# Encoder block with experts: weight conversions in even pieces, routing weights applied before the sum

### Which function is being tuned?

```python
def reference(x, c, ...):                      # x (8, 4096, 1024) float32, DEPTH = 1
    shift1, scale1, gate1, shift2, scale2, gate2 = split(silu(c) @ w_ada + b_ada, 6)
    h = rmsnorm(x, norm1_g) * (1 + scale1) + shift1
    zg, z, xbc, dt = split(h @ w_in + b_in)    # 4640 columns
    y_a = gmlp_mixer(zg, ...)                  # gelu, layernorm, 128x128 mixing per head, rmsnorm
    y_b = ssd_mixer(z, xbc, dt, ...)           # conv of width 5, SSD scan in both directions, 16 heads x 64
    x = x + gate1 * (concat([y_a, y_b]) @ w_out)
    h = rmsnorm(x, norm2_g) * (1 + scale2) + shift2
    x = x + gate2 * hier_moe(h, ...)
    return rmsnorm(x, final_g)

def hier_moe(h, w_rg, b_rg, w_re, b_re, w1, w3, w2):
    # top-1 of 4 groups, then top-2 of its 8 experts; comb holds 2 nonzero weights per token
    for e in range(32):
        a = silu(t @ w1[e]) * (t @ w3[e])      # 1024 -> 256
        out = out + comb[:, e:e + 1] * (a @ w2[e])
```

### What was edited?

The conversions are cut into pieces of 1 MB (`w_in` parts in two, experts in three), and issued at an even count per chunk: 62 pieces in the first loop and 50 in the second, in place of 22 and 18 whole jobs. Where a chunk issues two pieces, the second has the first as its mark. The list holds the token and its weight, 8 bytes per entry instead of 4; it is read back in one gather and `WSL` holds a weight for each row of a tile. `t_Y` multiplies by it as it evicts, so that the combine adds the two rows by TensorE with the identity and adds x once on VectorE. The weights and rows of the first tiles are issued in a new order.

```diff
-    tok_d = dsc("tok_s", [32 * CAP, 1], F32)
+    tok_d = dsc("tok_s", [32 * CAP, 2], F32)
...
-    jobs = [("z", k) for k in range(8)] + [("e", n) for n in range(32)]
+    jobs = [("z", k, i) for k in range(8) for i in range(2)] + [("e", n, i) for n in range(32) for i in range(3)]
...
-            dma("pool", lambda e: e.dma_start(out=wc_d[n * 128:(n + 1) * 128, 0:4096], in_=w13p[n * 128:(n + 1) * 128, :]),
-                ("wcc", n % 4), writes=[("wcd", n, 0)], nbytes=2 << 20, after=[mark])
-            dma("pool", lambda e: e.dma_start(out=wc_d[n * 128:(n + 1) * 128, 4096:6144], in_=w2p[n * 128:(n + 1) * 128, :]),
-                ("wcd", n % 4), writes=[("wcd", n, 1)], nbytes=(1 << 20) + 1, after=[mark])
+            q = slice(i * 2048, (i + 1) * 2048)
+            dma("pool", lambda e: e.dma_start(out=wc_d[r, q], in_=w13p[r, q] if i < 2 else w2p[r, :]),
+                ("wcc", n % 4, i), writes=[("wcd", n, i)], nbytes=(1 << 20) + 1, after=[mark])
...
-            if nd * 22 // NCH != (nd + 1) * 22 // NCH:
+            for i in range((nd + 1) * 62 // NCH - nd * 62 // NCH):
                 wjob(P.ops[-1])
...
                 dma("pool", lambda e, q=q, i=i: e.indirect_dma_start(out=tok_d[:, :], out_offset=IOA(ap=idx_all[:, c0 + q, i:i + 1], axis=0),
-                                                                    in_=tokv[:, c0 + q:c0 + q + 1], in_offset=None),
-                    ("hsc", q, i), reads=[(idx_all, c0, i), c2t, "tok0"], writes=[("tok", c0 + q, i)], nbytes=1 << 14)
+                                                                    in_=w_all[:, c0 + q, i, :], in_offset=None),
+                    ("hsc", q, i), reads=[(idx_all, c0, i), (w_all, c0), (w_all, "tok"), ("tok0", 0), ("tok0", 1)], writes=[("tok", c0 + q, i)], nbytes=1 << 14)
...
-        if c * 18 // (NCH - 4) != (c + 1) * 18 // (NCH - 4):
+        for i in range((c + 1) * 50 // (NCH - 3) - c * 50 // (NCH - 3)):
             wjob(P.ops[-1])
...
+    op("dve", lambda e: e.tensor_copy(out=WSL[:], in_=vt_.ap()[:, 128:128 + NTL]), writes=[vt_, WSL], dur=0.28)
...
-        op("dve", lambda e: e.tensor_tensor(out=y_[:], in0=v.ap(), in1=gate2_bc[:], op=ALU.mult), reads=[gate2_bc], writes=[v, y_], dur=1.22)
+        op("dve", lambda e: e.scalar_tensor_tensor(out=y_[:], in0=v.ap(), scalar=WSL[:, t:t + 1], in1=gate2_bc[:], op0=ALU.mult, op1=ALU.mult),
+           reads=[gate2_bc, WSL], writes=[v, y_], dur=1.28)
...
+    t_w(0)
+    t_w(1)
+    for n in range(NSTR):
+        t_h(n)
+        if n + 2 < NSTR:
+            t_w(n + 2)
...
-            for k in range(2):
-                op("dve", lambda e, y_=y_, x_=x_, k=k, c=c: e.scalar_tensor_tensor(out=x_[:], in0=y_[:, k, :], scalar=w_all[:, c, k:k + 1], in1=x_[:],
-                                                                                   op0=ALU.mult, op1=ALU.add),
-                   reads=[(y_, k), x_, (w_all, NCH - 1 if c == NCH - 1 else c // 4 * 4)], writes=[x_], dur=1.28)
+            v = P.ps(2, "C")
+
+            def mmk(e, v=v, y_=y_):
+                for n in range(2):
+                    for k in range(2):
+                        ins = e.matmul(v.ap(n, 1), lhsT=ident_bf, rhs=y_[:, k, n * 512:(n + 1) * 512], start=(k == 0), stop=(k == 1))
+                return ins
+            op("pe", mmk, reads=[(y_, 0), (y_, 1), cbf], writes=[v], dur=1.1)
+            op("dve", lambda e, v=v, x_=x_: e.tensor_tensor(out=x_[:], in0=v.ap(), in1=x_[:], op=ALU.add), reads=[x_], writes=[v, x_], dur=1.22)
```

More of the change, by code:

```diff
@@ L543, in build_nc @@
     dec_F = P.sbuf("dec_F", [128, NCH, 16], F32)
-    w_all = P.sbuf("w_all", [128, NCH, 2], F32)
+    w_all = P.sbuf("w_all", [128, NCH, 2, 2], F32)
+    WSL = P.sbuf("WSL", [128, NTL], F32)
     idx_all = P.sbuf("idx_all", [128, NCH, 2], I32)
@@ L554, in build_nc @@
     P.classes = {"P": [0, 1, 2, 3], "R": [0, 1, 2, 3], "Y": [4, 5, 6, 7], "G": [0, 1, 2, 3], "S": [4, 5, 6, 7],
-                 "T": [0, 1], "H": [2, 3], "Y2": [4, 5, 6, 7]}
+                 "T": [0, 1], "H": [2, 3], "Y2": [4, 5, 6, 7], "C": [0, 1, 2, 3, 4, 5, 6, 7]}
     def ld(eng, dst, src, name, nbytes=65536):
@@ L665, in build_nc @@
            reads=[cf, dsk_t], writes=[Ddiag], dur=0.39)
-    op("dve", lambda e: e.memset(carry[:].rearrange("p h d -> p (h d)"), 1048576.0), writes=[carry], dur=0.6)
-    dma("sp", lambda e: e.dma_start(out=tok_d.rearrange("(p n) o -> p (n o)", p=128), in_=carry[:].rearrange("p h d -> p (h d)")[:, 0:32 * CAP // 128]),
-        "tok0", reads=[carry], writes=["tok0"], nbytes=1 << 19)
+    tokz = [carry[:].rearrange("p h d -> p (h d)"), acc[:]]
+    for i in range(2):
+        op("dve", lambda e, i=i: e.memset(tokz[i], 1048576.0), writes=[(carry, acc)[i]], dur=0.6)
+    for i in range(2):
+        dma("sp", lambda e, i=i: e.dma_start(out=tok_d.rearrange("(i p n) o -> i p (n o)", i=2, p=128)[i], in_=tokz[i]),
+            ("tok0", i), reads=[(carry, acc)[i]], writes=[("tok0", i)], nbytes=1 << 19)
     cnt = {"x": 0, "cb": 0}
@@ L987, in wjob @@
             return
-        kind, n = jobs.pop(0)
+        kind, n, i = jobs.pop(0)
+        r = slice(n * 128, (n + 1) * 128)
         if kind == "z":
-            dma("pool", lambda e: e.dma_start(out=wz_d[n * 128:(n + 1) * 128, :], in_=w_in[n * 128:(n + 1) * 128, 0:3072]),
-                ("wzc", n), writes=[("wzd", n)], nbytes=(2 << 20) + 1, after=[mark])
-        else:
-            dma("pool", lambda e: e.dma_start(out=wc_d[n * 128:(n + 1) * 128, 0:4096], in_=w13p[n * 128:(n + 1) * 128, :]),
-                ("wcc", n % 4), writes=[("wcd", n, 0)], nbytes=2 << 20, after=[mark])
-            dma("pool", lambda e: e.dma_start(out=wc_d[n * 128:(n + 1) * 128, 4096:6144], in_=w2p[n * 128:(n + 1) * 128, :]),
-                ("wcd", n % 4), writes=[("wcd", n, 1)], nbytes=(1 << 20) + 1, after=[mark])
+            q = slice(i * 1536, (i + 1) * 1536)
+            dma("pool", lambda e: e.dma_start(out=wz_d[r, q], in_=w_in[r, q]), ("wzc", n % 4, i), writes=[("wzd", n, i)], nbytes=(1 << 20) + 1, after=[mark])
+        else:
+            q = slice(i * 2048, (i + 1) * 2048)
+            dma("pool", lambda e: e.dma_start(out=wc_d[r, q], in_=w13p[r, q] if i < 2 else w2p[r, :]),
+                ("wcc", n % 4, i), writes=[("wcd", n, i)], nbytes=(1 << 20) + 1, after=[mark])
     front(NT - 1)
@@ L1078, in build_nc @@
         dma("sp", lambda e, k=k: e.dma_start(out=wz[:, k, :], in_=wz_d[k * 128:(k + 1) * 128, :]), ("wzl", k % 4),
-            reads=[("wzd", k)], writes=[(wz, k)], nbytes=3 << 18)
+            reads=[("wzd", k, 0), ("wzd", k, 1)], writes=[(wz, k)], nbytes=3 << 18)
     hload(0)
@@ L1121, in build_nc @@
     op("dve", lambda e: e.memset(runc[:], 0.0), writes=[runc], dur=0.1)
+    for i in range(2):
+        op("dve", lambda e, i=i: e.tensor_copy(out=w_all[:, :, i, 0], in_=tokv), reads=[c2t], writes=[(w_all, "tok")], dur=0.2)
     WZ = [(wz, k) for k in range(8)]
@@ L1334, in router @@
         d(lambda e: e.scalar_tensor_tensor(out=t1(3), in0=t1(0), scalar=1.0, in1=t1(3), op0=ALU.add, op1=ALU.mult), [0, 3], [3])
-        d(lambda e: e.reciprocal(out=w_all[:, c0:c0 + n, 0], in_=t1(3)), [3], [(w_all, c0)])
-        d(lambda e: e.tensor_tensor(out=w_all[:, c0:c0 + n, 1], in0=w_all[:, c0:c0 + n, 0], in1=t1(0), op=ALU.mult), [(w_all, c0), 0], [(w_all, c0)])
+        d(lambda e: e.reciprocal(out=w_all[:, c0:c0 + n, 0, 1], in_=t1(3)), [3], [(w_all, c0)])
+        d(lambda e: e.tensor_tensor(out=w_all[:, c0:c0 + n, 1, 1], in0=w_all[:, c0:c0 + n, 0, 1], in1=t1(0), op=ALU.mult), [(w_all, c0), 0], [(w_all, c0)])
         d(lambda e: e.tensor_tensor(out=runc2(0), in0=runc[:], in1=ebase, op=ALU.add), [runc, c2t], [(rb, 1)])
@@ L1385, in build_nc @@
     et, etp, br, rw, sk = [carve(1) for i in range(5)]
-    dg, tokt = carve(128), carve(TSL)
+    dg, tokt = carve(128), carve(2 * TSL)
     nti = carve(32).bitcast(I32)
@@ L1392, in build_nc @@
     dk(lambda e: e.memset(ms[:, 0:1024], 0.0), [], NAMES, xw=WO, dur=0.5)
-    dk(lambda e: e.memset(tokt, 1048576.0), [], ["tokt"])
+    dk(lambda e: e.memset(tokt, 1048576.0), [], ["tokt"], dur=0.4)
     dk(lambda e: e.tensor_scalar(out=nti, in0=runc[:], scalar1=float(TSL - 1), scalar2=None, op0=ALU.add), [], ["nt"], [runc])
@@ L1437, in build_nc, with mmt @@
     vt_ = P.ps(1, "S")
-    op("pe", lambda e: e.matmul(vt_.ap()[:, 0:NTL], lhsT=tokt[0:NTL, :], rhs=ident_f[0:NTL, 0:NTL], start=True, stop=True),
-       reads=[(wout3, "tokt"), cf], writes=[vt_], dur=0.6)
+    tok2 = tokt[0:NTL, :].rearrange("p (n o) -> p o n", o=2)
+    def mmt(e):
+        for i in range(2):
+            ins = e.matmul(vt_.ap()[:, i * 128:i * 128 + NTL], lhsT=tok2[:, i, :], rhs=ident_f[0:NTL, 0:NTL], start=True, stop=True)
+        return ins
+    op("pe", mmt, reads=[(wout3, "tokt"), cf], writes=[vt_], dur=1.2)
     op("dve", lambda e: e.tensor_copy(out=IDXT[:], in_=vt_.ap()[:, 0:NTL]), writes=[vt_, IDXT], dur=0.28)
```

(11 more changed lines are left out.)

### What did one profiled run look like?

The page is one execution under the profiler, slowest core; times in us unless marked ns, Lnnn a source line. Parts: engine busy times, 40 slices in busy tenths (PEclk is TensorE's granted clock), DMA queues, the critical chain, the costliest instruction groups (busy, mean ns, idle before and its releaser), DMA issues.

```text
span 2598.8 us, 33363 instructions; the slowest of 8 cores (2578.4 to 2598.8 us)
## 1 busy us (share of the span) xinstructions
PE 1696.9 (65%) x9933; PEld 830.7 (32%) x10115; DVE 1494.4 (58%) x3108; ACT 1022.3 (39%) x1612; POOL 400.6 (15%) x433
## 2 busy tenths in 40 slices
PE   0587767888784787855784757677753477888400
PEld 0343333443342343422331323233331244444200
DVE  2456737774573587654674645567576244444597
ACT  4254544564462454433342423434341233333221
POOL 0000000000000000102010010101011444445462
PEclk9898888899997898878886878888876699999755
DMA  8447886355788644467448464573720668878598
GB/s 219 124 139 193 187 171 179 125 152 132 153 205 164 174 132 123 65 129 68 115 68 112 102 69 95 65 132 77 126 68 29 222 233 278 273 258 267 164 292 277
DMA packets 183073, 400.01 MB, mean 154 GB/s; under 512 B 75858, under 2 KB 88278, under 8 KB 173426
## 3 DMA queue, kind: packets, MB, share of 16 engines
q1 hardware_dynamic: 141650, 250.52, 31.6%
q0 software_dynamic: 41248, 147.36, 30.2%
HBM read 451.87 MB, written 166.77 MB: 238 GB/s over the span
## 4 chain that ended last, share of the span: by engine, by line
PE 37%; DMA 26%; issue 13%; DVE 13%; ACT 8%; SPq 1%; POOL 1%; DVEq 1%; another core or an unknown queue 0%; ACTq 0%; POOLq 0%
DMA yv<-y_s 9%; PE PS L1133 8%; PE PS L1255 7%; PE PS L1492 5%; PE PS L724 4%; DMA y_s<-yt 3%; PE PS L831 3%; DMA wt<-wc_s,IDXW 2%; PE PS L1518 2%; PE PS L1152 2%; DMA xin<-x 2%; PE PS L882 1%; PE PS L883 1%; DMA wo_s<-wob 1%; DMA convw_t<-convw 1%
## 5 line engine op out<-in xcount | busy, mean ns | idle before, releaser
L1133 PE MATMUL PS<-wz,hTc 128*128 128x512 bf16 x1505 | 397.2, 409 | 59.4 <-ACT gu L1160 43.5
L1255 PE MATMUL PS<-wout,yT 128*128 128x512 bf16 x1004 | 264.8, 427 | 147.8 <-DVE rtn L449 135.2
L1133 PEld LDWEIGHTS PS<-wz,hTc 128*128 128x128 bf16 x1536 | 155.6, 104 | 264.1 <-issue 120.3
L1255 PEld LDWEIGHTS PS<-wout,yT 128*128 128x128 bf16 x1024 | 107.9, 107 | 303.2 <-issue 212.9
L1492 PE MATMUL PS<-wt,hsT 128*128 128x512 bf16 x732 | 183.4, 392 | 21.3 <-DMA wt<-wc_s,IDXW 18.5
L1269 ACT ACTIVATE h2T<-PS 128x1024 bf16<-128x1024 bf16 x32 | 32.7, 1023 | 361.0 <-PE PS L1152 361.0
L724 PE MATMUL PS<-hT,winx 128*128 128x512 bf16 x751 | 168.1, 380 | 9.6 <-ACT pre L727 7.9
L1349 POOL DMA_INDIRECT tok_s<-c2t,idx_all x64 | 72.2, 1127 | 546.9 <-DVE lgt L1278 307.5
L1522 DVE TENSOR_TENSOR yst<-PS,gate_bc 128x1024 bf16<-128x1024 f32 x95 | 116.1, 1224 | 51.3 <-PE PS L1518 31.2
L1233 DVE TENSOR_TENSOR yv<-yv,ytm 128x1024 f32<-128x1024 f32 x31 | 37.9, 1223 | 182.9 <-DMA yv<-y_s 182.9
L993 POOL DMA_DIRECT2D wc_s<-w13p x32 | 17.0, 531 | 804.1 <-DVE lgt L1278 203.4
(11 more groups left out here) (299 smaller groups left out, 3455.0 us busy)
## 6 DMA issues: line engine op xcount, KB each, us to landing
wc_s<-w13p POOLq DMA_DIRECT2D x32, 1024.0 KB, 13.8
ys_s<-yst SPq DMA_DIRECT2D x95, 256.0 KB
xin<-x SPq DMA_DIRECT2D x32, 512.0 KB, 5.5
xin<-w_ada SPq DMA_DIRECT2D x32, 512.0 KB, 7.3
y_s<-yt SPq DMA_DIRECT2D x32, 512.0 KB
wc_s<-w2p POOLq DMA_DIRECT2D x32, 512.0 KB, 18.6
xr<-x SPq DMA_DIRECT2D x32, 512.0 KB
yv<-y_s SPq DMA_DIRECT2D x32, 512.0 KB, 9.4
```

The lines of the kernel that those rows point to most:

```text
L1133: e.matmul(v.ap(n, 1), lhsT=hT_[:, k, :], rhs=wz[:, k, c0:c0 + 512], start=(k == 0), stop=False)
L1255: ins = e.matmul(vo.ap(n, 1), lhsT=yt_[:, kc, :], rhs=wout3[:, kc, n * 512:(n + 1) * 512], start=(kc == 0), stop=(kc == 15))
```

### What were the times without the change?

| | |
|---|---|
| profiled execution, slowest core | 2598.8 us (all cores 2578.4 to 2598.8) |
| busy over the span | PE 65%, DVE 58%, ACT 39%, POOL 15% |
| chain that ended last | PE 37%, DMA 26%, issue 13%, DVE 13%, ACT 8% |
| of that, by wait | DMA yv<-y_s 9%, DMA y_s<-yt 3%, DMA wt<-wc_s 2% |
| y load, issue to landing, 1150 to 1930 us | 3.4 least, 10.8 median, 39.2 most |
| transfers from 1354 to 1394 us (experts converted: issues at 1354.12 and 1376.48) | software queue 84.4% of 16 engines, all queues 53 GB/s |
| transfers from 2455 to 2598 us | 274 GB/s, hardware queue 49.1%, software queue 36.1% |

### What happened to the run time?

New time over old: 0.9629, so faster.

The changed kernel took 2520.0 us (median of 4 runs, 2505.17 to 2546.14) against 2608.74 us for the kernel before (2598.89 to 2618.89). The ratio is 0.9629, 95% interval 0.9564 to 0.9694. That is 89 us by the medians and 97 us by the ratio (0.0371 x 2608.74). On some runs the cores of one die show a lower clock; ratios and comparisons leave these runs out.

The account below looks back on a forecast made before the run. Bound by late loads in the loop over 32 chunks and by transfers in the combine. Gains of 100, 25, 8 and 3 us, less 3 for the scatter, gave 2603 - 133 = 2470; plus 10 for collisions, 2480 us, range 2420 to 2555.

Parts of the forecast that it names:

- 100 us for the conversions in even pieces: Second loop, load of yv: waits of 183 us fall to 80 us, a gain of 100 us.
- 80 us of waits left: Second loop: 5 us of waiting behind a piece in perhaps half of the 32 chunks, 80 us in place of 183.
- a possible cost of 3 us: Stretch from 1930 to 2017 us: the scatter, which now waits for the weights too, may cost 3 us.
- one price of a conversion: Second loop: two experts hold the transfer engines for about 40 us, one piece for about 6.7 us, wherever issued.
- The forecast's case for a slower kernel: Second loop: each of 32 loads meets two pieces and costs 11 us, ending near 2650 us; slower by over 1%: 0.04.
- 33 us of other gains: Outside the yv wait: stores of y 25 us, combine 8, first tiles 3, less 3 for the scatter.
- a load to meet one piece in half of the chunks: Second loop: 6.7 us plus some 3.5 of the load's own, less 5.3 of slack, is 5 us of waiting.
- 25 us off this loop's waits for its stores of y: Backward (first) loop: waits for its stores of y, 78 us or 3% of the chain, give 25 us.
- 43 us less work on VectorE would bring 8 us: Combine: VectorE loses 43 us of work, but transfers are busy for 0.82 of 158 us; gain 8 us.
- 3 had been put on their new first order: Tiles: the order of the first tiles may bring 3 us.

### Why the forecast of the gain was nearly right, and what it missed

The forecast was 2480 us, 123 us under the first median of before, with 2420 to 2555 as its range. The time was 2520.0 us, inside the range; the gain was 89 to 97 us.

**The main cause.** The second loop, which runs forward over the 32 chunks, waited less for its load of y, for two reasons: the weight conversions went out as even pieces of 1 MB in place of whole experts of 3 MB (alone 50 us of the loop), and the list of routed tokens was scattered with 8 bytes an entry, token and weight, in place of 4 (alone 29 us; both together 93). VectorE's wait fell from 158 to 60 us (medians of the 8 cores) and the loop from 1061 to 958 us, 102 of the 120 us by which the median core became shorter. In eight profiles (before, after, and six variants) the loop follows that wait: 1061 us at 158, 1032 at 126.5, 1019 at 121, 1011 at 112, 984 at 83, 968 at 70, 958 at 60, 910 at 12.6, that is 1.04 us of loop for 1 us of wait between the ends ((1061 - 910) / (158.4 - 12.6)). Nothing else in the loop is needed to explain its length; its commonest product took a mean of 409 ns before and 410 after, on the slowest cores.

**The gain of the loop: size right, reason half right.** The forecast said 100 us for the conversions in even pieces, and 80 us of waits left. With the pieces alone the loop took 1011 us, a gain of 50 us, and 112 us of waits stayed. With the list of 8 bytes alone it took 1032 us, a gain of 29 us. With both it took 968 us, 93 us less, and in the changed kernel 958 us. So the forecast of the loop came out at its size by luck: about half of it was made by a part of the change for which it had only a possible cost of 3 us. These loops come from three sets of runs; by whole times, each against the kernel before beside it, the pieces alone gained 55 us, the list alone 57 to 74 (two runs), and both 133.

The step that failed is that one price of a conversion holds everywhere. It was read from a stall of 34.17 us on a load issued at 1355.02 us, put down to two experts: about 40 us for the two, 6.7 us for a piece, and one piece at most ahead of a load. But that stall stood behind a block of scatters with entries of 4 bytes, where the full transfer engines moved 28 GB/s, and for its first 16 us only one expert had been issued, since the second waited for a scatter to land. Behind the next block one expert alone cost 27.29 us. Behind an ordinary conversion, at 1436 us, the engines moved 146 GB/s, and the load there, issued 11 us later than the conversion, cost 5.13 us. Over all cores an expert landed after a median of 31.6 us behind a block of scatters and of 15.9 us elsewhere (53 and 73 landings in the trace). Two causes were counted as one. With the pieces alone a piece landed after 13 to 17 us behind a block and 7 us elsewhere, near the 6.7 us by luck; of the waits that stayed, 85 us stood behind the scatters and 27 elsewhere. The pieces cut the waits away from the scatters, 55.5 to 27.3 us, and those behind them from 105 to 85; the list alone cut those behind them to 70.

The forecast's case for a slower kernel has a wrong sum: 350 us of waits in place of 183, less its 33 us of other gains, end near 2737 us (2603 + 167 - 33) and not 2650. It didn't come: 60 us of waits stayed.

**Spacing, not size.** With the small pieces of a job issued together at the old marks, and all else as changed but for four pieces more in this loop, it took 1019 us and waited 121 us, near the 1032 and 126.5 us of whole conversions with the same list. So a smaller piece brings little; issuing it at another time, each behind the last, brings up to 61 us. Of these, 35 are shown on one chip: with even marks and the second piece of a chunk not held for the first, the loop took 984 us.

**What is left of the wait.** The forecast expected a load to meet one piece in half of the chunks, about 5 us each. In fact 50 of the 60 us stand behind the scatters, in waits that began within 40 us of the start of a block. GpSimd's queue is in order: it sits before the scatters until the router is done, 54 us in the rows below, and then lets out the pieces held up behind them. The timeline of POOL on core 2 of the changed kernel shows the last piece before a block of scatters (1451 to 1462 us), the first scatter and the four pieces behind the block:

```profile
1396.89 0.52 POOL L999 DMA_DIRECT2D wc_s<-w13p  x1 [5.05 <-DMA wc_s<-w2p]
1451.42 1.01 POOL L1355 DMA_INDIRECT tok_s<-w_all,idx_all  x1 [54.01 <-DVE lgt L1284]
...
1462.47 0.59 POOL L999 DMA_DIRECT2D wc_s<-w13p  x1
1470.07 0.54 POOL L999 DMA_DIRECT2D wc_s<-w13p  x1 [7.00 <-DMA tok_s<-w_all,idx_all]
1476.23 0.52 POOL L999 DMA_DIRECT2D wc_s<-w13p  x1 [5.62 <-DMA wc_s<-w13p]
1485.02 0.52 POOL L999 DMA_DIRECT2D wc_s<-w2p  x1 [8.27 <-DMA wc_s<-w13p]
```

The y load went out at 1463.38 us on that core, among them, and VectorE waited 14.01 us for it:

```profile
1482.62 1.23 DVE L1239 TENSOR_TENSOR yv<-yv,ytm 128x1024 f32<-128x1024 f32 x1 [14.01 <-DMA yv<-y_s]
```

So the pieces are even in the program and not on the queue: none for 65 us (1397 to 1462), then four in 23 us. The load is on another queue and still pays: from 1465 to 1473 us the transfer engines started 84 packets of the software queue, which carries the conversions, and none of the hardware queue, which carries the load; from 1473 to 1482 us they started 175 and 243. In the kernel before, behind the load issued at 1355.02 us, it was 37 and none for 16 us (1359 to 1375). The Trainium skill, "DMA: Bandwidth & Descriptors", section "Queues, rings and completion order", has an engine take turns, packet by packet, between the queues that have work. The trace agrees with that for the last 9 us of this load; the stretches without a packet of its queue don't fit it, and the measurement decides. What holds the load back in them isn't shown. With all conversions moved to the first loop the wait was 12.6 us, which shows that most of what is left is conversions too.

**The first loop: 25 us forecast, nothing came.** The forecast took 25 us off this loop's waits for its stores of y, without working the number out. The loop took 911.1 us before and 911.0 after. The waits view of core 6 from 100 to 900 us, total, times and longest, before:

```profile
DVE wob L979 <- DMA wo_s<-wob: 62.4, 11, 19.4
...
ACT junk L682 <- DMA xin<-x: 38.7, 8, 16.1
...
DVE yt L908 <- DMA y_s<-yt: 25.7, 5, 14.5
```

and after:

```profile
DVE wob L983 <- DMA wo_s<-wob: 70.1, 13, 16.8
...
ACT junk L686 <- DMA xin<-x: 52.5, 11, 16.6
...
DVE yt L912 <- DMA y_s<-yt: 13.3, 3, 5.8
```

The wait for the store of y fell by 12 us, as the forecast meant, and those for the load of x and the store of `wout` grew by 14 and 8. Two pairs of runs agree that this loop gains nothing: 922.0 us with whole conversions and 921.2 with the 62 pieces, both with the list of 8 bytes and on one chip; 917.0 with the pieces in bursts and 919.7 with even marks, on another. The change also puts more into this loop: 62 pieces where 8 parts and 14 experts made 58. With 50 more pieces there it grew by 221 us, 4.4 us each, so the 4 extra ones may cost some 18 us and hide a gain of that size; that is an estimate, as no run moved them alone.

**The combine: right.** The forecast held this stage to be bound by its transfers, so that 43 us less work on VectorE would bring 8 us; it brought 7 (163.7 to 157.0 us). VectorE's work fell from 124 to 88 us on the slowest cores, but the transfers were already busy for 0.82 of the stage and move the same rows. Weighting earlier and adding by TensorE took work from an engine that wasn't the limit. The tiles lost 7 us, of which 3 had been put on their new first order; with weighting, combine and first order as before they took 383.7 us and the combine 162.8, so that the two stages together owe this part of the change about 8 us. No ratio shows it: pieces and list without it took 0.9495 (0.9411 to 0.9579) of the time before on their chip, the whole change 0.9629 (0.9564 to 0.9694) on its own. Whether the chips make that difference is open.

**The slowest core.** Of the 120 us that the median core gained, the slowest gained 94: the two that were last after the change ended 39 and 38 us behind the median core (2504.5 and 2502.9 against 2465.4 us), with second loops of 977.5 and 976.5 against 958.5 us and first loops 9 and 6 us over the median. Why those took longer isn't shown.

### What carries over to other kernels?

When background transfers delay a load, look at the bytes moved while the engines are busy before putting a price on a transfer: a stretch at 28 GB/s and one at 146 GB/s, both full, have different causes. Even marks in the program don't make an even queue; look for what else stands in that queue in order, here the scatters that wait for the router. And taking work from an engine pays only where that engine ends the stage.

### What did the runs show of the hardware?

A block of scatters with entries of 4 bytes (64 DMAs of 128 entries in all, blocks of 8) made what followed slow. On one core all transfers together moved 28 and 32 GB/s at a busy share of 1.0 in the next 20 us with whole conversions, and 31 to 75 GB/s with pieces; with entries of 8 bytes from another tile the same stretches moved 112 to 117 and 97 to 107 GB/s. Over 40 such stretches of all cores the medians were 47 and 62 GB/s with 4 bytes, 91 and 106 with 8. The second loop was 29 us shorter with the list of 8 bytes, and 43 us shorter where the conversions were in pieces (1011 to 968); both compare profiles from different chips. The Trainium skill, "DMA: Bandwidth & Descriptors", section "Specifications", says that below 512 bytes a transfer becomes a read-modify-write; both entries lie under that, so by that rule alone the two lists would be slow alike, and the measurement decides. Whether the size of the entry or its source (a column of `c2t` against pairs in `w_all`) makes the difference stays open, as does why the effect outlasts the scatters.

While a load waited on the hardware queue, the 16 engines started only packets of the software queue for 16 us behind a block of 4-byte scatters (37 packets of 8 KB, 19 GB/s at a busy share of 0.89), and for 8 us behind one of 8-byte scatters (84 packets).

The first loop, with transfers busy for about two thirds of it (0.68 before and 0.69 after, cores' median from 100 to 900 us), took 4.4 us longer for each further piece of 1 MB: room in the share of busy time didn't hide them.
